# Stick-breaking attention: reverse sum by a scan on VectorE in place of a triangle matmul

### What does this kernel compute?

```python
# log A[t,s] = z_ts - sum_{j=s}^{t-1} softplus(z_tj), for s < t
z = einsum('bhqd,bhkd->bhqk', q_blk, kk) * scale
mask = arange(key_len)[None, :] < q_pos[:, None]
sp = where(mask, softplus(z), 0.0)
# rev[t,s] = sum over j >= s of sp[t,j]   (a reverse cumulative sum over the keys)
w = exp(where(mask, z - rev, -inf))
o = einsum('bhqk,bhkd->bhqd', w, vv)
```

### What does the change do?

Scores are formed with queries on partitions and keys along the free dimension (before: keys on partitions). VectorE scales them and adds a mask of -1e30 in one pass out of PSUM. ScalarE forms ln(1 + exp(-|z|)) in three passes. VectorE takes max(z, 0), adds both and sums them from the last key back to the first with `tensor_tensor_scan` on reversed slices (four scans a pair: 128 and 256 keys for each head), and subtracts the sum from the scores. ScalarE takes the exponential in a new step "weights", TensorE turns the weights by six transposes of 128x128, and ScalarE copies them out of PSUM, as the forgetting heads already did. The two passes of masking by multiplication, the triangle matmul and its constants go. Two steps, "sums" and "weights", are put one and two units after "scores".

```diff
--- before.py
+++ after.py
@@ -103,7 +103,7 @@
 
     quad_start = [(1 + max(j for j in range(NJ) if jobs[j][0] == q)) * JOB_UNITS for q in range(4)]
 
-    PAIR_STEPS = {"scores": (2, 11), "second": (5, 14), "values": (6, 17), "turn": (9, 20)}
+    PAIR_STEPS = {"scores": (2, 11), "sums": (3, 12), "weights": (4, 13), "second": (5, 14), "values": (6, 17), "turn": (9, 20)}
     steps = {}
     for q in range(4):
         steps.setdefault(quad_start[q], []).append(("qk", q, 0))
@@ -194,9 +194,8 @@
         ob = sb("ob", [P, 4, P])
         ident = sb("ident", [P, P])
         ones = sb("ones", [P, P])
-        tri_ge = sb("tri_ge", [P, P])
         tri_le = sb("tri_le", [P, P])
-        sb_off = sb("sb_off", [P, PW])
+        sb_neg = sb("sb_neg", [P, PW])
         fx_neg = sb("fx_neg", [P, PW])
         fx_bias = sb("fx_bias", [P, QUAD, PW])
         thin_hi = sb("thin_hi", [P, 3, CH, HEADS], F32R)
...
...
             for at in (0, 2 * P):
-                pool.affine_select(out=sb_off[:, at:at + P], in_=sb_off[:, at:at + P], compare_op=ALU.is_gt,
-                                   fill=-1.0, base=0, pattern=[[1, P]], channel_multiplier=-1).then_inc(consts, 1)
+                pool.affine_select(out=sb_neg[:, at:at + P], in_=sb_neg[:, at:at + P], compare_op=ALU.is_gt,
+                                   fill=NEG, base=0, pattern=[[-1, P]], channel_multiplier=1).then_inc(consts, 1)
                 pool.affine_select(out=fx_neg[:, at:at + P], in_=fx_neg[:, at:at + P], compare_op=ALU.is_ge,
                                    fill=NEG, base=0, pattern=[[-1, P]], channel_multiplier=1).then_inc(consts, 1)
...
@@ -799,10 +795,8 @@
                             nc.scalar.activation(qT[:], X[:, 0:2].rearrange("p a (h n) -> p (a h) n", h=2), ACT.Copy,
                                                  scale=gq[:, L:L + 1] if fx else 1.0).then_inc(qT_ready, 1)
                         elif name == "scores" and not fx:
-                            zp = X[:, 0:2, 0:PW]
-                            act.wait_ge(z_ps, np_ + 1)
-                            nc.scalar.activation(zs, zp, ACT.Copy, scale=SCALE).then_inc(z_scaled, 1)
-                            nc.scalar.activation(t1, zp, ACT.Abs, scale=SCALE).then_inc(act_own, 1)
+                            act.wait_ge(z_scaled, 4 * L + 2 * q + p + 1)
+                            nc.scalar.activation(t1, zs, ACT.Abs).then_inc(act_own, 1)
                             act.wait_ge(act_own, own.up())
                             nc.scalar.activation(t1, t1, ACT.Exp, scale=-1.0).then_inc(act_own, 1)
                             act.wait_ge(act_own, own.up())
@@ -815,11 +809,11 @@
                                                                bias=nm[:, 2 * a + n:2 * a + n + 1],
                                                                accum_out=lsum[:, 2 * n + a:2 * n + a + 1])
                             ins.then_inc(p_ready, 1)
-                        elif name == "second" and not fx:
+                        elif name == "weights" and not fx:
                             act.wait_ge(arg_ready, 4 * L + 2 * q + p + 1)
-                            nc.scalar.activation(wT[:], zs, ACT.Exp).then_inc(w_ready, 1)
+                            nc.scalar.activation(sp[:], zs, ACT.Exp).then_inc(sp_ready, 1)
                         elif name == "second":
-                            act.wait_ge(pT_ps, 4 * L + 2 * (q - 2) + p + 1)
+                            act.wait_ge(pT_ps, np_ + 1)
                             nc.scalar.activation(wT[:], X[:, 2:4, 0:PW], ACT.Copy).then_inc(w_ready, 1)
                         elif name == "values":
                             act.wait_ge(o_sum, np_ + 1)
@@ -1172,22 +1166,24 @@
                             else:
                                 nc.vector.tensor_copy(kv, kp).then_inc(kT_ready, 1)
                         elif name == "scores" and not fx:
+                            dve.wait_ge(z_ps, np_ + 1)
+                            mask = sb_neg[:].rearrange("p (o n) -> p o n", o=1).broadcast_to([P, 2, PW])
+                            nc.vector.scalar_tensor_tensor(out=zs, in0=X[:, 0:2, 0:PW], scalar=SCALE, in1=mask,
+                                                           op0=ALU.mult, op1=ALU.add).then_inc(z_scaled, 1)
                             dve.wait_ge(z_scaled, 4 * L + 2 * q + p + 1)
+                            nc.vector.tensor_scalar(sp[:], zs, 0.0, None, ALU.max).then_inc(dve_own, 1)
+                            own.up()
+                        elif name == "sums" and not fx:
+                            dve.wait_ge(dve_own, own.n)
                             dve.wait_ge(z_ln, 4 * L + 2 * q + p + 1)
-
-                            nc.vector.scalar_tensor_tensor(out=sp[:], in0=zs, scalar=0.0, in1=t1, op0=ALU.max,
-                                                           op1=ALU.add).then_inc(dve_own, 1)
+                            for a in range(2):
+                                for s, e in ((0, P), (P, PW)):
+                                    back = slice(e - 1, s - 1 if s else None, -1)
+                                    ins = nc.vector.tensor_tensor_scan(sp[:, a, back], sp[:, a, back], t1[:, a, back], 0.0,
+                                                                       ALU.add, ALU.add)
+                            ins.then_inc(dve_own, 1)
                             dve.wait_ge(dve_own, own.up())
-                            for a in range(2):
-
-                                ins = nc.vector.scalar_tensor_tensor(out=sp[:, a], in0=sb_off[:], scalar=1.0,
-                                                                     in1=sp[:, a], op0=ALU.add, op1=ALU.mult)
-                            ins.then_inc(sp_ready, 1)
-                            for a in range(2):
-                                ins = nc.vector.scalar_tensor_tensor(out=zs[:, a], in0=sb_off[:], scalar=-NEG,
-                                                                     in1=zs[:, a], op0=ALU.mult, op1=ALU.add)
-                            ins.then_inc(dve_own, 1)
-                            own.up()
+                            nc.vector.tensor_tensor(zs, zs, sp[:], ALU.subtract).then_inc(arg_ready, 1)
                         elif name == "scores":
                             dve.wait_ge(z_ps, np_ + 1)
                             dve.wait_ge(bias_ready, 2 * L + q - 1)
@@ -1205,10 +1201,6 @@
                                     ins = nc.vector.tensor_reduce(nm[:, 2 * a + n:2 * a + n + 1], zs[:, a, s:e],
                                                                   AX.X, ALU.max, negate=True)
                             ins.then_inc(m_ready, 1)
-                        elif name == "second" and not fx:
-                            dve.wait_ge(rev_ps, 4 * L + 2 * q + p + 1)
-                            dve.wait_ge(dve_own, own.n)
-                            nc.vector.tensor_tensor(zs, zs, X[:, 2:4, 0:PW], ALU.subtract).then_inc(arg_ready, 1)
                         elif name == "values":
                             po = X[:, 0].rearrange("p (g n) -> p g n", n=P)
                             dve.wait_ge(o_ps, np_ + 1)
@@ -1699,24 +1691,11 @@
                             for a in range(2):
                                 hd = 2 * p + a
                                 qh, kh = qT[:, hd], kT[:, hd]
-                                if fx:
-                                    nc.tensor.matmul(X[:, a, 0:P], qh[:, 0:P], kh[:, 0:P], start=True, stop=True)
-                                    ins = nc.tensor.matmul(X[:, a, P:PW], qh[:, P:2 * P], kh, start=True, stop=True)
-                                else:
-                                    nc.tensor.matmul(X[:, a, 0:2 * P], kh[:, 0:P], qh, start=True, stop=True)
-                                    ins = nc.tensor.matmul(X[:, a, 2 * P:PW], kh[:, P:2 * P], qh[:, P:2 * P],
-                                                           start=True, stop=True)
+                                nc.tensor.matmul(X[:, a, 0:P], qh[:, 0:P], kh[:, 0:P], start=True, stop=True)
+                                ins = nc.tensor.matmul(X[:, a, P:PW], qh[:, P:2 * P], kh, start=True, stop=True)
                             ins.then_inc(z_ps, 1)
-                        elif name == "second" and not fx:
-
-                            pe.wait_ge(sp_ready, 4 * L + 2 * q + p + 1)
-                            for a in range(2):
-                                nc.tensor.matmul(X[:, 2 + a, 0:PW], tri_ge[:], sp[:, a], start=True, stop=False)
-                                ins = nc.tensor.matmul(X[:, 2 + a, P:2 * P], ones[:], sp[:, a, 2 * P:PW],
-                                                       start=False, stop=True)
-                            ins.then_inc(rev_ps, 1)
                         elif name == "second":
-                            pe.wait_ge(p_ready, 4 * L + 2 * (q - 2) + p + 1)
+                            pe.wait_ge(p_ready if fx else sp_ready, 4 * L + 2 * (q % 2) + p + 1)
```

(7 more changed lines are left out.)

### What did one profiled run look like?

One profiled execution on the slowest core, in us unless ns is written; L12 is line 12 of the kernel. 1 busy time (PEld: TensorE's weight loads), 2 busy tenths in 40 slices (PEclk: granted clock), 3 DMA queues, 4 the chain that ended last, 5 costly groups with the idle time before them and its releaser, 6 DMA issues.

```text
span 2253.1 us, 29145 instructions
## 1 busy us (share of the span) xinstructions
PE 2220.0 (99%) x10242; PEld 1824.2 (81%) x10242; DVE 1567.1 (70%) x1724; ACT 1237.9 (55%) x1524; POOL 375.7 (17%) x180
## 2 busy tenths in 40 slices
PE   9999999999999999999999999999999999999997
PEld 7888888888888888888877888888877888888875
DVE  5557686666655566665554466686679999999998
ACT  5445554454444444444435445454458788877885
POOL 2121212222222222222212111221220000000000
PEclk9999999999999999999999999999999999999999
DMA  8454554555555656555554464545589999999996
GB/s 308 164 182 149 168 201 151 191 182 188 190 182 188 203 186 204 186 186 186 186 175 161 150 200 150 187 161 196 191 314 352 369 368 367 361 381 363 363 361 233
DMA packets 258149, 517.50 MB, mean 230 GB/s; under 512 B 9444, under 2 KB 13684, under 8 KB 256628
## 3 DMA queue, kind: packets, MB, share of 16 engines
q1 hardware_dynamic: 254624, 504.61, 65.4%
q0 software_dynamic: 3312, 11.90, 1.7%
q10 hardware_dynamic: 144, 0.05, 0.0%
HBM read 510.91 MB, written 13.65 MB: 233 GB/s over the span
## 4 chain that ended last, share of the span: by engine, by line
PE 78%; DVE 10%; issue 4%; ACT 4%; DMA 3%; DVEq 0%; ACTq 0%; POOL 0%; SPq 0%; POOLq 0%
PE acc L1584 20%; PE acc L1586 20%; PE acc L1585 20%; PE acc L1874 4%; PE acc L1876 4%; PE acc L1875 4%; DVE w_lo L992 3%; DMA scr<-tokens_dram,slot_token 2%; ACT w_hi L650 2%; DMA more_raw<-in_moe_w_up 1%; PE X L1855 1%; PE X L1688 1%; DVE sm L997 1%; DVE nat L1144 1%; PE X L1612 0%
## 5 line engine op out<-in xcount | busy, mean ns | idle before, releaser
L650 ACT ACTIVATE w_hi<-raw 128x1024 fp32r<-128x1024 f32 x744 | 778.1, 1058 | 601.3 <-PE acc L1586 550.3
L992 DVE TENSOR_TENSOR w_lo<-raw,w_hi 128x1024 fp32r<-128x1024 f32 x606 | 758.0, 1269 | 473.1 <-ACT w_hi L650 470.5
L1584 PE MATMUL acc<-w_hi,a_hi 128*128 128x512 f32 x1632 | 643.3, 394 | 5.8 <-DVE w_lo L992 4.1
L1586 PE MATMUL acc<-w_hi,a_lo 128*128 128x512 f32 x1632 | 636.1, 390 | 0.0
L1585 PE MATMUL acc<-w_lo,a_hi 128*128 128x512 f32 x1632 | 635.5, 389 | 0.0
L579 POOL TENSOR_TENSOR w_lo<-raw,w_hi 128x1024 fp32r<-128x1024 f32 x138 | 338.2, 2451 | 1295.6 <-ACT w_hi L650 996.2
L1584 PEld LDWEIGHTS acc<-w_hi,a_hi 128*128 128x128 f32 x1632 | 306.5, 188 | 70.3 <-DVE w_lo L992 3.8
L1586 PEld LDWEIGHTS acc<-w_hi,a_lo 128*128 128x128 f32 x1632 | 306.3, 188 | 64.9
L1585 PEld LDWEIGHTS acc<-w_lo,a_hi 128*128 128x128 f32 x1632 | 306.7, 188 | 61.2
L1874 PE MATMUL acc<-w_hi,a_hi 128*128 128x512 f32 x752 | 301.8, 401 | 4.1 <-DVE w_lo L992 4.0
L1876 PE MATMUL acc<-w_hi,a_lo 128*128 128x512 f32 x752 | 293.6, 390 | 0.0
(11 more groups left out here) (237 smaller groups left out, 1490.9 us busy)
## 6 DMA issues: line engine op xcount, KB each, us to landing
raw<-in_w_in SPq DMA_DIRECT2D x111, 1024.0 KB, 5.1
raw<-in_moe_w_gate SPq DMA_DIRECT2D x64, 1024.0 KB, 13.2
more_raw<-in_moe_w_up SPq DMA_DIRECT2D x64, 1024.0 KB, 13.2
raw<-in_dense_w_gate SPq DMA_DIRECT2D x44, 1024.0 KB, 5.2
raw<-in_dense_w_up SPq DMA_DIRECT2D x44, 1024.0 KB, 5.1
raw<-in_dense_w_down SPq DMA_DIRECT2D x44, 1024.0 KB, 5.1
raw<-in_w_out SPq DMA_DIRECT2D x32, 1024.0 KB, 5.3
raw<-in_moe_w_down SPq DMA_DIRECT2D x32, 1024.0 KB, 12.3
```

What stands on the lines that cost most here:

```text
L650: nc.scalar.activation(w_hi[:, slot], raw_tile(tile)[1][:, u % TILE_UNITS], ACT.Copy)\
L992: nc.vector.tensor_tensor(w_lo[:, slot], raw_tile(u // TILE_UNITS)[1][:, u % TILE_UNITS], w_hi[:, slot].bitcast(F32), ALU.subtract).then_i ...
L1584: nc.tensor.matmul(dst, hi, w_hi[:, slot, c], start=first and c == 0, stop=False)
L1586: ins = nc.tensor.matmul(dst, lo, w_hi[:, slot, c], start=False, stop=last and c == UNIT_CHUNKS - 1)
```

### How long did it take before?

| what | value |
|---|---|
| time, median of 3 | 2255.45 us (2255.32 to 2255.62) |
| the profiled execution: span | 2253.1 us |
| TensorE busy (PE) | 2220.0 us, 99% of the span |
| VectorE busy (DVE) | 1567.1 us, 70% |
| ScalarE busy (ACT) | 1237.9 us, 55% |
| GpSimd busy (POOL) | 375.7 us, 17% |
| granted TensorE clock, mean | 0.997 of full speed |
| ScalarE, one pass over a pair's 128x768 from SBUF | 0.85 us |
| VectorE, one pass over a pair's 128x768 | 0.95 us |
| split of a unit: ScalarE, VectorE, GpSimd | 1.06, 1.23, 2.4 us |
| TensorE, first weight load of a pair's suffix sums (first quad) | at 101.18 us |

### What happened to the run time?

The kernel now needs 0.77% more time.

The kernel after the change takes 2272.68 us (median of 4, 2270.82 to 2274.18) against 2255.39 us before on the same chip: a ratio of 1.0077 (95% interval 1.0062 to 1.0091), 17.3 us slower. The profiled executions span 2271.7 and 2253.1 us, 18.6 us apart.

The account below looks back on a forecast made before the run. TensorE (99% busy) was taken as the bound: 9 us saved alone would give 2246 us; with waits, a net 0 to 3.5 us per quad, times four, gave 2255 to 2269. Forecast 2263 us, range 2252 to 2273.

Parts of the forecast that it names:

- TensorE's saved work: On TensorE, suffix-sum products (1.88 us) give way to six transposes (about 0.75): 1.1 us a pair, 9 us over eight pairs.
- The longer chain behind a queued split: First pair of a quad: next unit's ScalarE and VectorE splits, queued ahead of the scans, end near 99.3; weights at 103.3.
- The length of the scans: On VectorE: a 256-element scan takes 0.67 us, one of 128 an estimated 0.4, the four of a pair 2.1 us.
- GpSimd's hold: GpSimd's low part falls on VectorE's scans and holds them: 2.4 us in the first pair, about 1 at TensorE in the second.
- The size of the waits: TensorE before the weights: 2.2 us in a first pair, none in a second undisturbed; hold adds 2.4 and about 1.
- The term that was left out: TensorE's first-pair wait counted as its length only: 2.2 us, eating both pairs' saving; nothing for the clock afterwards.
- The rival that the added passes are themselves the cost: From the experiments, not the prediction: added passes cost the time, scans slow by themselves, engines loaded; no chance given.

### Why was the prediction right in direction and low in size?

The main cause of the measured outcome: TensorE, which limits the kernel, now waits 20.6 us in all for the attention weights of the eight pairs of stick-breaking heads, 3.5 us in the first pair of each quad and about 1.6 in the second, and its granted clock falls to half at the four long waits, which costs 7.4 us more; against that stand 8.6 us of TensorE work saved. The weights are late because VectorE's scans queue behind the split of the next unit of weights and run beside GpSimd's low part of a split, which holds them. The sum, 20.6 + 7.4 - 8.6 = 19.4 us, compares with 18.6 us between the two profiled spans and 17.3 us between the medians; waits of 1.4 us for the normed output of heads, which the kernel before had and the kernel after has not, bring it to 18.0.

- **TensorE's saved work.** The prediction put it at 1.1 us a pair, 9 us in all, from the duration of the suffix products and of transposes. It set a distance between starts (1.88 us) against a listed duration (0.75); like for like it is 1.88 against 0.81, which gives 1.07 and 8.6. Right in the main, and shown to be real: with the logarithm written to PSUM and the scans put ahead of the split, the same algorithm ran in 2246.6 us, 7.6 us under the kernel before.
- **The longer chain behind a queued split.** The prediction had the scans of a first pair start at 99.3 because a split on ScalarE and one on VectorE stand ahead of them. They started at 99.56. With the scans moved ahead of VectorE's split and nothing else changed, they also came ahead of GpSimd's low part; the first pairs' waits went and the kernel took 2250.9 us.
- **The length of the scans.** From one scan of 256 elements in the kernel before (0.67 us) the prediction made 2.1 us for four. Undisturbed they took 1.88 to 1.90. One of 128 elements takes 0.405 us and one of 256 takes 0.662, so 128 more elements cost 0.26 us, against 0.135 for an ordinary pass (512 elements in 0.69 us, 1024 in 1.23). The Trainium skill says, in "DVE: opcode table, instruction layouts, handler registers and perf-mode slots", section 6 "Datapath and trigger behaviour", that the built-in scan runs at half throughput; the trace agrees.
- **GpSimd's hold.** The prediction expected scans and GpSimd's low part to meet, as two multiplies of the kernel before had (3.24 us beside a low part, about 1.0 without). They met in all eight pairs: 4.05 to 4.15 us, 2.2 more than undisturbed, as those multiplies had been held (3.24 less 1.03); the prediction put the hold at 2.4. With one operand of the scans in PSUM they took 1.88 us beside the same low part, and the kernel 2257.6 us. The Trainium skill's "SBUF — State Buffer", section "Who interferes with whom", says that a VectorE instruction with two SBUF inputs contends with a GpSimd instruction that reads SBUF, and that one with at most one SBUF input (outside VectorE's two-port modes) does not; the two runs agree, 4.05 against 1.88 us.
- **The size of the waits.** Predicted with the hold: 4.6 us in a first pair, about 1 in a second. Measured: 3.5 and about 1.6. In the first pair the chain from scores to weights took 11.7 us in place of the 12.3 foreseen, and TensorE's wait began 8.2 us after the scores in place of 7.8. Per quad that is 5.15 us in place of 5.6, less the 2.15 saved: 3.0 us, or 12 us in all, which gives 2267 us, inside the 2255 to 2269 that the prediction worked out. The forecast of 2263 stands between scans held and scans not held, and was low in part for that; the hold was there every time.
- **The term that was left out.** The step that failed is the one that counted a wait as its own length only ("it waits 2.2 us, which eats the saving"). No term of the sum priced what TensorE does after a wait. At each of the four waits of 3.5 us the granted clock went to half for several microseconds, and products of 512 columns started 0.43 in place of 0.23 us apart. With TensorE kept busy on spare products during the wait, and the weights as late as before, the clock stayed full and the kernel took 2265.3 us in place of 2272.7: 7.4 us. The terms of the prediction end at 2269 us; that 2272.68 still lies below the upper bound of 2273, by 0.3 us, is luck, as no term stood behind those last 4 us.

The rival that the added passes are themselves the cost falls: with the same passes, the kernel took 2254.0 us when TensorE's turn of the weights and the steps behind it were placed later, and 2250.9 when the scans were placed earlier.

### What carries over to other kernels?

Work taken off the limiting engine pays only if the replacement's chain still ends before that engine arrives; write the chain down in order of each engine's queue, with what stands ahead of each step, and see which other engine's work is released by it. In an in-order queue a short step placed behind a routine one can both come late and meet a neighbour: here moving one step by one unit was worth 21.8 us (2272.7 to 2250.9). Price a wait of TensorE as its length plus what the clock loses after it, and read the granted clock in the windows around each new wait.

### What did the runs show of the hardware?

- The hold is passed on. Once the scans read one operand from PSUM, the subtraction behind them, with two operands in SBUF, took 1.47 us (2.33 in a second pair) in place of 0.96 beside the same low part.
- The clock did not fall at one fixed length of wait. In the kernel after, it fell at all four waits of 3.5 us and at none of the four of 1.5 to 1.7 us. With the logarithm in PSUM it fell at two of four waits of 1.85 to 1.86 us: at the first of layer 0 it stayed at 1.00, at the second it fell, and six transposes then took 1.39 in place of 0.87 us. With the turn placed later it fell at one of two waits of 2.47 us. So a wait of this size has an uncertain price.
